# Layer 0's second-mixer projections as three rounded passes

## The chip, the cores and the metric

The kernel runs on one core of a Trainium2 chip (trn2). The metric is the device time of one execution, in microseconds (us). A core has TensorE (PE, with its weight loads as PEld), VectorE (DVE), ScalarE (ACT), GpSimd (POOL) and SyncE (SP), which run side by side and wait for each other by semaphores. SP's queue issues nearly all loads from HBM; they share 16 DMA engines. SBUF is the memory on the chip, PSUM the eight banks that TensorE writes.

## The reference

The model has two blocks with two layers each, on 256 tokens of width 1024. The first block (an mLSTM and neighbourhood mixer, differential attention, memory attention, gated feed-forward layers) is not touched. The second block keeps a second sequence beside x, a context of 256 tokens. Its layer projects both, mixes them in four ways, and ends in a mixture of 16 experts:

```
h = rms_norm_2(x, n1) * (1 + sc1) + sh1
hc = rms_norm_2(xc, n1) * (1 + csc1) + csh1
a_b, a_c, a_h, b_v, b_g, c_q, c_k, c_v, d_q, d_k, d_v = split_proj(h @ w_in)
...
ya = short_conv_mixer(a_b, a_c, a_h, conv_a)
yb = conformer_conv(b_v, b_g, conv_b, conv_b_bias, cln_g, cln_b)
yc = window_attention(apply_rope(q_heads(c_q), cos, sin), ...)
yd = global_attention(apply_rope(rms_norm_2(q_heads(d_q), qn_g), cos, sin), ...)
x_new = x + g1 * (jnp.concatenate([ya, yb, yc, yd], axis=-1) @ w_out)
h2 = rms_norm_2(x_new, n2) * (1 + sc2) + sh2
x_new = x_new + g2 * expert_choice_ffn(h2, router, w_gate, w_up, w_down)
```

The change is in `h @ w_in` and `hc @ w_in` of layer 0: 1024 x 2304 weights, 512 tokens.

## The kernel before

Each engine has one long program, written out by hand in `build`. Sizes: `P` = 128 partitions, `KC` = 8 chunks of the width 1024, `SEQ` = 256 tokens.

**Two ways to multiply.** The first block multiplies by `passes`: weight and data are each kept as a high part, rounded to the type float32r, and a low part, the rest, also rounded. A product is three passes: high by high, low by high, high by low (lines 624, 625, 626 in the profile). Of the weights, ScalarE writes the high part (`split_through`, line 1733) into one of 4 places of `ring_r` ("HI slots") and GpSimd subtracts it from the raw weights, in place (line 1638), chunk by chunk; TensorE waits chunk by chunk (`chunk_split`). Raw weights lie in 7 places, 6 of `ring` and `spare`. The high parts of the data lie in the first two places of the ring (`m_hi`, `x_hi`), the low parts in `xT_r`. The second block multiplies in float32: one instruction, two records in the profile.

**Layer 0 of block two, before.** Weights come in blocks of `IN2_BLOCKS`: b (bv0, bv1, bg0, bg1), d (dq0, dq1, dk0, dv), c (cq0, cq1, ck0, cv), ab (ab0, ab1, ac0, ac1), ah (ah0, ah1), each in two units of 4 chunks. They are loaded into a ring of 12 places in order; the output weights ("out2") and the experts follow in the same ring, each load behind the last reader of the unit 12 places before. TensorE's order: the context half of b (`chunk_half`, L1149), the transposes of the hidden rows (L1165), the other half of b; then block d: queries (`queries`, L1198), dk0 (`chunk`, L1189), dv (`values2`, L1206), gate rows (L1127), the refolded router (L1258, L1261); block c in the same way, with the sums of squares of the query norms (L1217) and the rotations of cq0 and cq1 (L1224); ab0, the rotations of ck0, dq0, dq1, the transposes of the convolution's output (L1235), the rotation of dk0, ab1, the scores of the first two attention units (L824), ac0, ac1. Behind the transposes of the normalised rows (L1285) the attention begins, with ah0 and ah1 behind its first units. Then out2 (L1332), the router and the experts (L1374).

**Beside it.** ScalarE empties the banks (L1765), does the sigmoids of bg (L2135) and the roots of the norms (L2153). VectorE computes half of h from the transposed rows (L2750), the gated input (L2766), a convolution with 31 taps for two chunks (L2771 once and L2773 30 times, each), the norms of dq and dk (L2794, L2800, L2802), the rotations (L2781 to L2784), and then the attention's maxima and sums. GpSimd prepares the gates and the router until 1036 (L1667 to L1691) and does the short convolution behind ah1 (L1699 to L1704).

## Time and profile before

| | |
|---|---|
| median of 3 runs | 2422.28 us (2420.02 to 2424.28) |
| the profiled execution | 2422.65 us, span 2420.8 us |
| TensorE busy | 2184.5 us (90%) |
| VectorE busy | 752.7 us (31%) |
| ScalarE busy | 633.9 us (26%) |
| GpSimd busy | 740.4 us (31%) |
| mean granted TensorE clock | 0.961 |
| HBM read | 633.17 MB |

The times in the rows below are us from the start of the span. A timeline row is a run of like instructions: its start, its length from the first's start to the last's end, engine, line, operation, destination and sources, shape and count; in square brackets the idle time of the engine before it and what ended that. TensorE's records overlap, so the time of one is read from the distance of starts. "PEclk" is the granted clock of TensorE as a share of 2.4 GHz.

### The profile page before, as it was taken

What the parts mean: (1) busy time and instruction counts of PE and PEld (TensorE: products, weight loads), DVE (VectorE), ACT (ScalarE), POOL (GpSimd) and SP (SyncE); (2) the same over time, 40 slices, a digit from 0 to 9 for tenths busy, and PEclk for the clock granted to TensorE, in tenths of its full rate; (3) what the DMA queues carried; (4) which work ended last, traced back from release to release, by engine and by line L of the source; (5) the groups of instructions that cost most, each with busy time, mean ns of one, the idle gap of its engine ahead of it and who ended that gap; (6) DMA issues with size and microseconds to landing.
All of it is one profiled execution on the core that took longest, in us unless ns stands there. A gap on an engine that the chain in (4) does not pass through costs nothing.

```text
span 2420.8 us, 32870 instructions
## 1 busy us (share of the span) xinstructions
PE 2184.5 (90%) x13382; PEld 1350.8 (56%) x13382; DVE 752.7 (31%) x1440; ACT 633.9 (26%) x925; POOL 740.4 (31%) x624
## 2 busy tenths in 40 slices
PE   7998999999799999999999999999889995888885
PEld 7876789878687898865543333333257642222221
DVE  4864220122622212377623222222147420010101
ACT  3544333444544334112512000010022420000001
POOL 7665367897183777710300000000010200000000
PEclk9999999999899999999999999999999998999998
DMA  9433759755157697441215899999962369999997
GB/s 299 140 120 125 261 198 325 236 183 174 36 187 252 209 324 238 149 173 38 84 52 209 347 428 428 429 429 429 423 226 83 127 279 424 427 428 428 429 428 306
DMA packets 151381, 635.98 MB, mean 263 GB/s; under 512 B 7816, under 2 KB 14216, under 8 KB 120920
## 3 DMA queue, kind: packets, MB, share of 16 engines
q1 hardware_dynamic: 148224, 623.78, 66.3%
q0 software_dynamic: 2608, 9.25, 1.4%
q8 instruction: 86, 1.41, 0.2%
q10 hardware_dynamic: 424, 1.22, 0.1%
q14 instruction: 39, 0.32, 0.0%
HBM read 633.17 MB, written 1.05 MB: 262 GB/s over the span
## 4 chain that ended last, share of the span: by engine, by line
PE 65%; DMA 19%; DVE 7%; POOL 4%; ACT 2%; issue 2%; SPq 1%; DVEq 0%; ACTq 0%; POOLq 0%
PE bank L1374 14%; PE bank L624 9%; PE bank L626 9%; PE bank L625 9%; DMA ring<-in_w_gate 8%; DMA ring<-in_w_up 7%; DMA ring<-in_w_down 4%; PE bank L1189 4%; PE bank L1332 3%; POOL ring_r L1638 2%; PE bank L847 2%; PE bank L970 2%; PE bank L1198 2%; PE bank L824 1%; PE bank L1206 1%
## 5 line engine op out<-in xcount | busy, mean ns | idle before, releaser
L1374 PE MATMUL bank<-ring,arena 128*32 128x512 f32 x4424 | 651.5, 625 | 127.0 <-DMA ring<-in_w_gate 54.6
L1638 POOL TENSOR_TENSOR ring_r<-ring,ring_r 128x512 fp32r<-128x512 f32 (+1 forms) x468 | 574.9, 1270 | 294.1 <-ACT ring_r L1733 265.1
L1374 PEld LDWEIGHTS bank<-ring,arena 128*32 128x32 f32 x4424 | 191.5, 114 | 562.3 <-issue 536.4
L624 PE MATMUL bank<-ring_r 128*128 128x256 f32 (+1 forms) x1504 | 463.5, 308 | 13.0 <-POOL ring_r L1638 7.8
L626 PE MATMUL bank<-xT_r,ring_r 128*128 128x256 f32 x1248 | 354.3, 284 | 0.0
L625 PE MATMUL bank<-ring_r 128*128 128x256 f32 x1104 | 312.4, 283 | 0.0
L624 PEld LDWEIGHTS bank<-ring_r 128*128 128x128 f32 x1504 | 289.3, 192 | 35.9 <-issue 16.7
L1733 ACT ACTIVATE ring_r<-ring 128x2048 fp32r<-128x2048 f32 (+1 forms) x119 | 216.7, 1827 | 288.7 <-DMA ring<-in_ffn_w_gu 139.9
L626 PEld LDWEIGHTS bank<-xT_r,ring_r 128*128 128x128 f32 x1248 | 239.6, 192 | 0.0
L625 PEld LDWEIGHTS bank<-ring_r 128*128 128x128 f32 x1104 | 211.6, 192 | 0.7 <-issue 0.5
L1667 POOL TENSOR_TENSOR arena<-const 128x1024 f32<-128x1024 f32 x6 | 12.0, 2002 | 592.0 <-DVEq L2284 522.6
L1765 ACT ACTIVATE arena<-bank 128x512 f32<-128x512 f32 (+1 forms) x144 | 83.6, 581 | 257.1 <-PE bank L836 72.0
L2252 ACT ACTIVATE arena<-bank 128x512 f32<-128x512 f32 x24 | 13.0, 594 | 486.6 <-PE bank L1374 486.6
L2964 DVE TENSOR_TENSOR x<-x,bank 128x512 f32<-128x512 f32 x80 | 52.0, 684 | 218.3 <-PE bank L1451 217.7
L1189 PE MATMUL bank<-xT,ring 128*128 128x512 f32 (+1 forms) x320 | 110.7, 504 | 1.9 <-ACTq L2200 1.9
L1638 POOL TENSOR_TENSOR spare_r<-spare,ring_r 128x512 fp32r<-128x512 f32 x76 | 100.5, 1360 | 12.0 <-ACT ring_r L1733 7.2
L1189 PEld LDWEIGHTS bank<-xT,ring 128*128 128x128 f32 x320 | 63.0, 199 | 44.7 <-issue 37.1
L2939 DVE TENSOR_TENSOR arena<-bank,arena 128x512 f32<-128x512 f32 x24 | 15.5, 686 | 232.6 <-PE bank L1374 232.6
L626 PE MATMUL bank<-ring_r 128*128 128x512 f32 x208 | 84.3, 405 | 0.0
L624 PE MATMUL bank<-ring_r,arena_r 128*128 128x512 f32 (+1 forms) x208 | 79.3, 381 | 2.2 <-POOL ring_r L1638 2.0
L1699 POOL TENSOR_TENSOR arena<-arena 128x512 f32<-128x512 f32 (+1 forms) x4 | 3.8, 950 | 250.6 <-ACTq L1771 250.4
L625 PE MATMUL bank<-ring_r,arena_r 128*128 128x512 f32 (+1 forms) x208 | 78.5, 378 | 0.0
(358 smaller groups left out, 2719.6 us busy)
## 6 DMA issues: line engine op xcount, KB each, us to landing
ring<-in_w_gate SPq DMA_DIRECT2D x52, 2048.0 KB, 17.3
ring<-in_w_up SPq DMA_DIRECT2D x52, 2048.0 KB, 17.3
ring<-in_w_down SPq DMA_DIRECT2D x40, 2048.0 KB, 18.2
ring<-in_ada_w SPq DMA_DIRECT2D x41, 1024.0 KB, 7.5
ring<-in_w_down SPq DMA_DIRECT2D x41, 1024.0 KB, 18.4
ring<-in_ffn_w_gu SPq DMA_DIRECT2D x35, 1024.0 KB, 5.7
ring<-in_w_up SPq DMA_DIRECT2D x18, 1024.0 KB, 8.7
ring<-in_w_gate SPq DMA_DIRECT2D x17, 1024.0 KB, 5.0
```

Of the source, the lines that this page charges most:

```text
L624: pe.matmul(dst, w_hi, v_hi, start=first, stop=False)
L625: pe.matmul(dst, w_lo, v_hi, start=False, stop=False)
L626: return pe.matmul(dst, w_hi, v_lo, start=False, stop=last)
L847: mm = pe.matmul(b[p0:p0 + dv, 256 * i:256 * i + 256], u["v"][kb][:, i * dv:(i + 1) * dv], probsT_of(u)[:, kb, :], start=(kb == 0), stop=( ...
L970: mm = pe.matmul(b[32 * j:32 * j + 32, :], scT[:, UK * h + k, :], ws[j][:, k], start=(h == 0 and k == 0), stop=(h == 1 and k == UK - 1))
L1189: mm = pe.matmul(b[:, 0:n], wb(c)[:, at:at + P], xT[:, c, 0:n], start=(c == 0), stop=(c == KC - 1))
L1332: mm = pe.matmul(b[:, :], src[:, t * P:t * P + P], wb(c), start=(c == 0), stop=(c == KC - 1))
L1374: mm = pe.matmul(dst[nb][CAP * b:CAP * b + CAP, :], src[:, c, CAP * b:CAP * b + CAP], rooms[b % G], start=bi_first, stop=bi_last)
L1638: pool.tensor_tensor(lo[:, c], whole[:, c], hi_of(u)[:, c, 0:n], ALU.subtract).then_inc(*signal("w_lo", (u, c)))
L1733: act.activation(hi_of(u)[:, 0:kc, 0:n_col], room_of(slot)[:, 0:kc, 0:n_col], ACT.Copy).then_inc(*signal("w_hi", u))
L1765: link(act.activation(dst, src, func))
L2964: dve.tensor_tensor(xs, xs, bank[bank_at][:, :], ALU.add).then_inc(m["sum_free"], 1)
```

## The change

Layer 0's projections of block two are done by `passes`. Their weights become units like those of the first block: loaded into the 7 raw places, rounded by ScalarE, subtracted by GpSimd. The data's high part `h_hi` lies in the ring's first two places, its low part `h_lo` in `xT_r`. The values dv and cv are computed transposed, like a query, and turned by four transposes (`turn_values`). The query columns of the weights are reordered on their way in, so that both layers read a query as one block of 128 columns. In block b, TensorE now goes through the chunks outside and the four banks inside. The ring of 12 begins with out2, whose first load waits for the last reader of ah.

```diff
-    first2 = [key[0] for key, _ in units].index("in2")
+    first2 = [key[0] for key, _ in units].index("out2")
...
+        h_hi, h_lo = ring_r[:, MEM_HI:X_HI + 1].rearrange("p s a b -> p (s a b)").rearrange("p (c n) -> p c n", c=KC), xT_r
...
+                def split_chunk(name, wb, at, wait=False):
+
+                    key = ("c", layer, name)
+                    b = open_bank(key, LATE_BANK[name]) if name in LATE_BANK else dense_bank(key)
                     for c in range(KC):
-                        if not first and name == "bv0" and c % 2 == 0:
-                            pe.wait_ge(*after("hT_odd" if c // 2 % 2 else "hT", (layer, 0, c // 2)))
-                        mm = pe.matmul(b[:, SEQ * s:SEQ * s + SEQ], wb(c)[:, at:at + P], xT[:, c, SEQ * s:SEQ * s + SEQ],
-                                       start=(first and c == 0), stop=(not first and c == KC - 1))
-                    return mm
+                        mm = passes(b[:, :], wb(c, at, wait), (h_hi[:, c], h_lo[:, c]), c == 0, c == KC - 1)
+                    mm.then_inc(*filled_now(key))
...
-                    for name, at, b in early:
-                        chunk_half(name, b, wb0, at - IN2_BLOCKS[0][1], 0, False)\
-                            .then_inc(bank_full[fills[("c", layer, name)][0]], 1)
-                        last_fill[0] = full(("c", layer, name))
+                    for c in range(KC):
+                        if c % 2 == 0:
+                            pe.wait_ge(*after("hT_odd", (layer, 0, c // 2)))
+                        for name, at, b in early:
+                            mm = passes(b[:, 0:SEQ], wb0(c, at - IN2_BLOCKS[0][1], False), (h_hi[:, c, 0:SEQ], h_lo[:, c, 0:SEQ]), False, c == KC - 1)
...
+                def turn_values(name):
+
+                    pe.wait_ge(*after("proj", ("vT", name)))
+                    b = dense_bank(("vt", name))
+                    for t in range(4):
+                        mm = pe.transpose(b[:, P * t:P * t + P], qk[:, VT_AT[name], P * t:P * t + P], ident)
...
+            in2_at = place[unit_at[("in2", 0, "b", 0)]]
+            lows(0, in2_at + 2)
...
                 ins.then_inc(*signal("spread", layer))
+                if layer == 0:
+                    lows(in2_at + 2, len(split_units))
...
-                    roots(n0 + 2, follow_blocks(("down", layer, 0), ("down", layer, 1)))
+                    roots(n0 + 2, lambda short: split_through(place[unit_at[("in2", 0, "b", 1)]]))
...
                     norm_rows(0, range(T2))
+                    split_through(place[unit_at[("in2", 0, "d", 1)]])
...
+                if layer == 0:
+                    split_through(place[unit_at[("in2", 0, "c", 1)]])
...
+                values_in("dv")
+                if layer == 0:
+                    split_through(place[unit_at[("in2", 0, "ab", 1)]])
                 squares(("dq0", "dq1"))
                 gate_rows()
...
+                values_in("cv")
+                if layer == 0:
+                    split_through(place[unit_at[("in2", 0, "ah", 1)]])
+                roots(("dk0",))
...
-                    for j in (1, 3):
+                    for j in range(4):
                         key = ("h", layer, 0, j)
-                        dve.wait_ge(*full(key))
+                        dve.wait_ge(*after("hT", (layer, 0, j)))
                         for c in (2 * j, 2 * j + 1):
-                            ins = dve.tensor_scalar(xT[:, c, 0:SEQ], bank_of(key)[:, 256 * (c % 2):256 * (c % 2) + 256], gain[:, 0, c, 0:1],
-                                                    shift(layer, 0)[:, c, 0:1], ALU.mult, ALU.add)
+                            part = bank_of(key)[:, 256 * (c % 2):256 * (c % 2) + 256]
+                            ins = dve.tensor_scalar(part, part, gain[:, 0, c, 0:1], shift(layer, 0)[:, c, 0:1], ALU.mult, ALU.add)
                         link(ins)
+                        both_parts = bank_of(key)[:, :].rearrange("p (a b) -> p a b", a=2)
+                        hi, lo = (v[:, 2 * j:2 * j + 2, 0:SEQ] for v in (h_hi, h_lo))
+                        link(dve.tensor_tensor(lo, both_parts, hi, ALU.subtract))
```

GpSimd, from the end of its preparation of the router to the short convolution, before (L1691 is the end of the preparation, L1699 the start of the convolution):

```order
L1688 TENSOR_TENSOR arena<-router,const 128x128
L1691 TENSOR_TENSOR arena<-arena 128x2x64
L1691 TENSOR_TENSOR arena<-arena 128x2x32
L1691 TENSOR_TENSOR arena<-arena 128x2x16
L1699 TENSOR_TENSOR arena<-arena 128x2x256
L1700 TENSOR_SCALAR arena<-arena,cols 128x512
```

The same place in the changed kernel (L1677 is the subtraction of the high part):

```order
L1736 TENSOR_TENSOR arena<-arena 128x2x64
L1736 TENSOR_TENSOR arena<-arena 128x2x32
L1736 TENSOR_TENSOR arena<-arena 128x2x16
L1677 TENSOR_TENSOR spare_r<-spare,ring_r 128x512 x4
L1677 TENSOR_TENSOR ring_r<-ring,ring_r 128x512 x20
L1677 TENSOR_TENSOR ring_r<-ring,ring_r 128x256 x4
L1677 TENSOR_TENSOR spare_r<-spare,ring_r 128x256 x4
L1746 TENSOR_TENSOR arena<-arena 128x2x256
L1747 TENSOR_SCALAR arena<-arena,cols 128x512
```

The subtractions of blocks d, c, ab and ah stand between the two; those of block b stand before the preparation.

ScalarE, from the root of the rows' norm to the gate rows, before (L1765 empties a bank, L2135 is the sigmoid, L2147 squares):

```order
L2099 ACTIVATE std<-mv 128x2
L2124 ACTIVATE xT<-bank,const,gain 128x256 x4
L1765 ACTIVATE arena<-bank 128x512 x2
L2135 ACT_TABLE_LOAD
L2135 ACTIVATE arena<-bank 128x512 x2
L1765 ACTIVATE arena<-bank 128x512 x3
L1765 ACTIVATE arena<-bank 128x4x128
L2147 ACTIVATE arena<-arena 128x512 x2
L1765 ACTIVATE arena<-bank 128x512 x4
```

The same place in the changed kernel (L1780 is the rounding copy, L1812 empties a bank, L2204 squares):

```order
L2146 ACTIVATE std<-mv 128x2
L1780 ACTIVATE ring_r<-spare 128x2048
L1780 ACTIVATE ring_r<-ring 128x2048
L2172 ACTIVATE ring_r<-bank,const,gain 128x256 x8
L1812 ACTIVATE arena<-bank 128x512 x2
L2181 ACT_TABLE_LOAD
L2181 ACTIVATE arena<-bank 128x512 x2
L1780 ACTIVATE ring_r<-ring 128x2048 x2
L1812 ACTIVATE arena<-bank 128x512 x4
L1780 ACTIVATE ring_r<-ring 128x2048 x2
L2204 ACTIVATE arena<-arena 128x512 x2
L1812 ACTIVATE arena<-bank 128x512 x4
```

Block d is rounded before the hidden rows, block c behind the sigmoids, block ab behind dv and ahead of the squares and the gate rows.

## Rows read from the trace of the kernel before

**Rows 1.** The page's first line

```profile
span 2420.8 us, 32870 instructions
```

**Rows 2.** Timeline of TensorE in the changed stage and behind it

```profile
1019.90 13.97 PE L1149 MATMUL bank<-xT,ring 128*128 128x256 f32 x64
...
1035.60 14.08 PE L1149 MATMUL bank<-xT,ring 128*128 128x256 f32 x64
...
1070.46 7.31 PE L1206 MATMUL bank<-ring,xT 128*128 128x128 f32 x64
...
1098.09 7.03 PE L1189 MATMUL bank<-xT,ring 128*128 128x512 f32 x16
...
1122.86 0.60 PE L1224 MATMUL bank<-arena,const 128*128 128x256 f32 x2
...
1130.25 3.72 PE L824 MATMUL bank<-arena 64*128 64x256 f32 x16
...
1222.98 3.70 PE L1332 MATMUL bank<-ring,arena 128*128 128x512 f32 x8 [0.68 <-DVEq L2284]
...
1309.29 13.05 PE L1374 MATMUL bank<-ring,arena 128*32 128x512 f32 x96 [2.92 <-DVE arena L2932]
```

**Rows 3.** Timeline of TensorE: rounded passes of the first block, 256 and 512 columns

```profile
699.75 0.28 PE L626 MATMUL bank<-xT_r,ring_r 128*128 128x256 f32 x1
...
705.37 0.28 PE L626 MATMUL bank<-xT_r,ring_r 128*128 128x256 f32 x1
...
963.43 0.40 PE L626 MATMUL bank<-ring_r,arena_r 128*128 128x512 f32 x1
...
967.63 0.40 PE L626 MATMUL bank<-ring_r,arena_r 128*128 128x512 f32 x1
```

**Rows 4.** Timeline of VectorE in the changed stage

```profile
1034.79 0.99 DVE L2750 TENSOR_SCALAR xT<-bank,gain,const 128x256 f32<-128x256 f32 x2 [2.64 <-PE bank L1165]
...
1051.96 23.59 DVE L2773 SCALAR_TENSOR_TENSOR arena<-arena,cols 128x512 f32<-128x512 f32 x30
...
1100.10 0.69 DVE L2794 TENSOR_SCALAR arena<-bank 128x512 f32<-128x512 f32 x1 [0.22 <-DVE arena L2773]
...
1109.64 0.75 DVE L2802 SCALAR_TENSOR_TENSOR arena<-arena,cols 128x512 f32<-128x512 f32 x1
1113.59 0.42 DVE L2781 TENSOR_TENSOR arena<-bank,const 128x256 f32<-128x256 f32 x1 [3.20 <-PE bank L1224]
...
1127.69 0.42 DVE L2784 TENSOR_TENSOR arena<-arena 128x256 f32<-128x256 f32 x1
```

**Rows 5.** Timeline of GpSimd around the changed stage

```profile
999.72 10.03 POOL L1638 TENSOR_TENSOR ring_r<-ring,ring_r 128x512 fp32r<-128x512 f32 x8
...
1171.74 1.18 POOL L1699 TENSOR_TENSOR arena<-arena 128x512 f32<-128x512 f32 x1 [135.88 <-ACTq L1771]
```

**Rows 6.** Timelines of GpSimd and VectorE in the first block, near 40 and 80 us

```profile
46.37 5.02 POOL L1638 TENSOR_TENSOR spare_r<-spare,ring_r 128x512 fp32r<-128x512 f32 x4
...
71.53 12.50 POOL L1638 TENSOR_TENSOR ring_r<-ring,ring_r 128x512 fp32r<-128x512 f32 x8 [14.98 <-ACT ring_r L1733]
...
40.90 14.52 DVE L2493 SCALAR_TENSOR_TENSOR arena<-arena,cols 128x256 f32<-128x256 f32 x1
...
80.05 2.83 DVE L2493 SCALAR_TENSOR_TENSOR arena<-arena,cols 128x256 f32<-128x256 f32 x2
...
87.48 2.05 DVE L2493 SCALAR_TENSOR_TENSOR arena<-arena,cols 128x256 f32<-128x256 f32 x4
```

**Rows 7.** Timeline of ScalarE, a rounding copy of the first block

```profile
994.90 1.92 ACT L1733 ACTIVATE ring_r<-ring 128x2048 fp32r<-128x2048 f32 x1 [5.02 <-PE bank L626]
```

**Rows 8.** TensorE behind a pause (timeline), and a window 6 us on (columns as in rows 9)

```profile
807.82 1.97 PE L957 MATMUL bank<-const,x 128*128 128x128 f32 x8 [4.17 <-DVE x L2346]
...
814.00:816.00 2.00, 2.00 (x12) 2.00 (x11) 0.00 (x0) 0.00 (x0) 2.00 (x3) 0.50 0.11 39
```

**Rows 9.** A window of layer 0's experts: PE, PEld, DVE, ACT, POOL busy, PEclk, DMA share, GB/s

```profile
1580.00:1600.00 20.00, 15.76 (x148) 5.27 (x139) 1.29 (x2) 0.00 (x0) 0.00 (x0) 1.00 1.00 427
```

More of the change, by code:

```diff
@@ L1272, in _ @@
                             scores(u)
-                        chunk("ac0", wb, 2 * P)
-                        chunk("ac1", wb, 3 * P)
-                    elif blk == "b" and layer:
+                        gated("ac0", wb, 2 * P)
+                        gated("ac1", wb, 3 * P)
+                        read(("in2", layer, "ab"), 2)
+                    elif blk == "b":
                         for name, at in CHUNKS.items():
@@ L1648, in _, with lows @@
                         .then_inc(*signal("lam_in", 0, 16))
+            def lows(first, last):
+                for i in range(first, last):
+                    low_parts(i, split_units[i])
+            in2_at = place[unit_at[("in2", 0, "b", 0)]]
+            lows(0, in2_at + 2)
             if stop:
```

109 lines of the change are left out of this document (74 added, 35 removed).

## The prediction

> **What bounds the kernel now.** I read the page first, then the timelines of the stage that changes, engine by engine, then the places where VectorE and GpSimd work at once, then the granted clock after a pause of TensorE, and last what happens behind the stage. The profiled execution took 2422.65 us, span 2420.8 [rows 1]; the median of the runs shown is 2422.28, so the sum made against the profile stands 0.4 us above one made against the median.
>
> The changed stage is TensorE's stretch from 1019.9 to about 1171 us. The reader should see in its timeline that no pause worth naming stands before any of its rows [rows 2]: TensorE looks like the bound. A chunk of eight 128x512 products takes 7.03 us, one half of block b (256 columns, 32 products) 13.97, a values block 7.31. VectorE's timeline says how thin that is. It does the 31-tap convolution from 1051.4 to 1099.9, the two query norms until 1110.4, pauses 3.2 us for TensorE's rotation of cq0, and ends the last rotation at 1128.1 [rows 4]. TensorE's last rotation begins at 1122.86 and the scores, which need VectorE's last rotation, at 1130.25 [rows 2]. So two chains of nearly equal length meet at 1130: VectorE has 2.1 us of slack there. GpSimd is idle from 1036 to 1171.7 [rows 5].
>
> Behind the stage, TensorE's experts run from 1309.3 [rows 2] against DMA engines busy the whole time at 427 GB/s [rows 9]. The first group's weights are there before that in both kernels, since the ring's places come free in the stage. So what the stage gains or loses should reach the end at one to one.
>
> **What the change removes.** All layer 0 projections of block two go from float32 products to three rounded passes. The rates come from the first block's rounded products [rows 3]: 48 steps of 256-column passes from 699.75 to 705.37 are 0.117 us each, 18 steps of 512-column passes from 963.43 to 967.63 are 0.233. A half of block b becomes 96 x 0.117 = 11.2 us (before 13.97, saves 2.7), twice. A 512-column chunk becomes 24 x 0.233 = 5.6 us (before 7.03, saves 1.43); there are 12. The two values blocks become 5.6 plus four transposes, about 0.6, which saves 1.1 each. TensorE's own work falls by 5.5 + 17.2 + 2.2 = 25 us. If that were the path, this would be the answer; it isn't.
>
> **What it adds, and where.** ScalarE gets ten rounding copies: 1.9 us for 128x2048 [rows 7], half for ah's two. GpSimd gets 32 subtractions of 128x512 and 8 of half width. Eight of 128x512 took 10.03 us [rows 5], 1.254 each. Block b's 8 fall behind down's, at 1009.8 to 1020, on an engine that waits there; ScalarE rounds b while TensorE works on down. They cost nothing. If they came late, TensorE's first half would start late by as much. Block d's 8 run from 1036 to 1046, where VectorE reads its data from PSUM; nothing. Loads use the first block's raw places, which become free while TensorE works on down, but for ab1, ah0 and ah1, which wait for blocks b and d and still come some 20 us before use. The output weights and experts now wait on the SP queue for block ah, near 1175: 14 MB at 427 GB/s are 33 us, done near 1208, and TensorE needs the first at 1223 [rows 2]. No cost.
>
> Now in order of time. (a) The context half of b ends at 1031.1; the transposes wait for VectorE's rows and end at 1034.2. (b) The hidden rows' low part is now made in two steps: ScalarE 1.0 us, then VectorE 0.99 for two scalings and about 0.7 for a subtraction from a bank [rows 4], with hand-offs. TensorE waits about 2.1 us for the first pair, then needs 2.8 us a pair where VectorE supplies one in 2.0. It ends block b at 1047.5 (before 1049.6). (c) All four banks of b fill together, so ScalarE drains them behind TensorE, with a table load between: last at 1051.0. The convolution starts at 1051.9; before it was 1051.4, half a microsecond ahead of the multiply-adds at 1051.96 [rows 4].
>
> (d) **The term that decides.** ScalarE rounds block c right behind those drains, so GpSimd's 8 subtractions for c start at about 1053; those for ab start at about 1073, when block d's places are read. Both fall inside VectorE's 62 convolution operations. The trace of before has one stretch where the very same kind of operation, a multiply-add with two inputs in SBUF, runs beside the same subtraction: VectorE's pair at 80.05 took 2.83 us, inside GpSimd's row of 8 subtractions; four without GpSimd take 2.05 [rows 6]. That is 1.42 against 0.51 a piece: 0.9 us lost per GpSimd operation, VectorE and GpSimd taking turns. GpSimd's 8 take 12.50 us there, 1.56 each. For twice the columns I keep 0.9, since what is waited for is GpSimd's operation, whose length is the same. 16 x 0.9 = 14.4 us. The convolution ends at 1051.9 + 48.5 + 14.4 = 1114.8 (before 1099.9). Bounds: nothing, if operations slide past each other, and the full 16 x 1.254 = 20.1, if VectorE stands still while GpSimd works, as one operation at 40.90 did for 14.52 us beside 12 subtractions back to back (three rows like the one at 46.37) [rows 6].
>
> The Trainium skill's page "SBUF — State Buffer", section "Who interferes with whom", says that a VectorE instruction with two SBUF inputs contends with a GpSimd instruction that reads SBUF, by an exclusive lock, the other fully blocked. The trace agrees that it contends. Taken to the letter, turns of 1.254 + 0.786 us would lose 1.25 a piece, 5.7 us more in all than the rows' 0.9; that is the second rival below.
>
> (e) Behind the convolution VectorE's chain took 28.2 us, of which 3.2 were the pause for TensorE, which goes [rows 4]. I add 1.5 for ah's 8 half subtractions, which fall on norms and rotations with two SBUF inputs. The last rotation ends at 1114.8 + 25.0 + 1.5 = 1141.3 (before 1128.1).
>
> (f) TensorE has long been ready: it finishes block c near 1103, 10 us before VectorE frees the bank of the dq0 sums that the dk0 sums need, and it pauses again before the rotation of dk0, which waits for its norm until about 1135. Behind that stands ab1, and the scores behind ab1. After a pause of 4.2 us in the trace, with work again from 807.8 on, the granted clock was still 0.50 between 814 and 816 [rows 8]; that is the lower level, 1.2 GHz. ab1 takes 5.6 us at the full and about 9 at the mixed clock, so the scores start between 1141.5 and 1145.3. I take the middle, 1143.5: 13.2 later than before. It is TensorE's queue itself that holds ab1, ac0 and ac1 behind that wait; nothing else can fill it.
>
> (g) After the scores TensorE is the bound again until ah1: ac0, ac1, ah0, ah1 save 4 x 1.43 = 5.7. GpSimd's short convolution starts behind ah1 as before and VectorE waits for it as before. Net 13.2 - 5.7 = 7.5 us later at ah1 and at the end. ScalarE's two splits for ab before the gate rows also delay the refolding by some 3 us; that lies under VectorE's convolution.
>
> **Sum.** 2422.65 + 7.5 = 2430.2; I say 2430.
>
> **The rivals.** First, **GpSimd and VectorE do not disturb each other** (or hardly) in this place: the chain is then 1114.8 - 14.4. For it: of the operations beside GpSimd only those few were measured, at half the width. Then the last rotation ends at about 1125.5, the norm of dk0 at 1119.6; TensorE, with c done at 1103.3, still waits for that norm, does ab1 until 1125.6, starts the scores 4.5 us earlier than before, and gains 5.7 behind: 10 us faster, 2412. It decides from the loss per operation: below about 0.45 us (7.2 us less than mine) the change breaks even, near 2423. Against it: the pair shows the full step, the same row of GpSimd is stretched by a quarter, and one more operation stands still. I give a fifth to a result faster by over 0.2%, 2412 to 2417, and a tenth to the one between.
>
> Second, **VectorE waits out each GpSimd operation whole**: 20.1 instead of 14.4, so 2436. For it the standstill at 40.90; against it, the pair at 80.05, which is the same operation and got its turns. 0.15.
>
> Third, **the clock**: a second and third fall on top, or a fall in the 2.1 us pause before block b's second half. With ab1 wholly at 1.2 GHz (10.2 us) the scores start at 1146.5: 2433. This lies inside my range.
>
> Fourth, that the change **does not do what it says**: if a rounded pass took as long as one of the two records of a float32 product (0.44 us), a chunk would take 24 x 0.44 = 10.5 us instead of 7.03, and the twelve alone would cost 42. The rows of the first block, with the same tiles, leave no room for that; 0.02.
>
> **How the numbers follow.** A measurement of this kernel can tell a difference of about 0.2%, 4.8 us. Forecast and clock rival 0.53, whole waiting 0.15, break-even 0.10, no disturbance 0.20, the rest 0.02. Slower by over 0.2% (above 2427.1) is 0.68, within 0.12, faster 0.20. The forecast's own range is 2425 to 2434. The range given reaches up to the whole waiting with a clock fall and down past break-even to the half of the first rival: 2415 to 2438.
>
> **What would show it.** The convolution's 60 multiply-adds should have a mean above their 0.75 us, about 16 of them 1.6 to 1.7, and the stretch should be 62 to 64 us where it was 48.5. GpSimd's 16 subtractions in it should take longer than 1.25 each. TensorE should pause for VectorE before the dk0 sums (some 10 us) and before the rotation of dk0. Rounded passes should step at 0.117 and 0.233. The prediction is wrong if the convolution stays near 49 us, if TensorE waits for GpSimd instead, or if the experts begin earlier than 1309.3.

## The result: 0.27% slower, and the profile after

The changed kernel takes 2428.98 us (median of 12 runs, 2421.25 to 2440.47), the kernel before it on the same chips 2422.56 us (12 runs, 2414.97 to 2427.34). The ratio is 1.0027 with a 95% interval of 1.0015 to 1.0040, so 6.4 us slower. The profiled execution took 2434.24 us, 11.6 more than the profiled one of before. It is one of the slower of the twelve, and not all of its difference belongs to the change. ScalarE's table loads in the first block, which the change does not touch, show where it fell behind. First the kernel before, then the changed one (timeline of ScalarE, 90 to 240 us):

```profile
97.43 1.28 ACT L1883 ACT_TABLE_LOAD   x1
224.17 1.28 ACT L1785 ACT_TABLE_LOAD   x1
```

```profile
97.95 1.28 ACT L1930 ACT_TABLE_LOAD   x1
229.50 1.28 ACT L1832 ACT_TABLE_LOAD   x1
```

The step from 0.5 to 5.3 us between these rows goes with the granted clock, which was lower in this execution, above all from 139 to 145 us (1.00 before, 0.73 here) and from 169 to 181 us (1.00 before, 0.83 and 0.89 in the two halves here). The stage of the change starts at 1019.90 before [rows 2] and at 1025.85 here, 5.95 later. All times of the stage are therefore compared as distances from block b's first product. The page's first line and the timeline of TensorE in the stage and behind it:

```profile
span 2432.4 us, 32872 instructions
```

```profile
1025.85 0.27 PE L626 MATMUL bank<-ring_r 128*128 128x256 f32 x1
...
1038.19 1.94 PE L1180 MATMUL bank<-const,arena 128*128 128x128 f32 x16 [0.95 <-DVE arena L2801]
...
1041.91 0.38 PE L626 MATMUL bank<-ring_r 128*128 128x256 f32 x1 [1.78 <-DVEq L2349]
...
1123.50 2.04 PE L1235 MATMUL bank<-arena,const 128*128 128x512 f32 x2 [10.70 <-DVEq L2352]
...
1142.49 1.22 PE L1242 MATMUL bank<-arena,const 128*128 128x256 f32 x2 [3.35 <-DVEq L2349]
...
1150.23 3.72 PE L826 MATMUL bank<-arena 64*128 64x256 f32 x16
...
1324.39 13.30 PE L1412 MATMUL bank<-ring,arena 128*32 128x512 f32 x96 [2.91 <-DVE arena L3004]
```

Against [rows 2]: where no pause stood, there are now pauses of 1.8, 10.7 and 3.4 us, each with VectorE as releaser. The scores start 124.4 us behind block b's first product (before 110.4), the experts 298.5 behind it (before 289.4). VectorE and GpSimd in the same stretch (timelines, against [rows 4] and [rows 5]):

```profile
1059.40 0.55 DVE L2843 TENSOR_SCALAR arena<-arena,cols 128x512 f32<-128x512 f32 x1
1059.98 38.07 DVE L2845 SCALAR_TENSOR_TENSOR arena<-arena,cols 128x512 f32<-128x512 f32 x30
...
1098.79 23.59 DVE L2845 SCALAR_TENSOR_TENSOR arena<-arena,cols 128x512 f32<-128x512 f32 x30
1122.60 0.69 DVE L2866 TENSOR_SCALAR arena<-bank 128x512 f32<-128x512 f32 x1 [0.22 <-DVE arena L2845]
...
1147.85 0.43 DVE L2856 TENSOR_TENSOR arena<-arena 128x256 f32<-128x256 f32 x1
```

```profile
1060.44 13.35 POOL L1677 TENSOR_TENSOR ring_r<-ring,ring_r 128x512 fp32r<-128x512 f32 x8 [8.65 <-ACT ring_r L1780]
1080.20 13.37 POOL L1677 TENSOR_TENSOR ring_r<-ring,ring_r 128x512 fp32r<-128x512 f32 x8 [6.40 <-ACT ring_r L1780]
...
1186.52 1.18 POOL L1746 TENSOR_TENSOR arena<-arena 128x512 f32<-128x512 f32 x1 [52.32 <-ACTq L1818]
```

Both of GpSimd's rows of eight subtractions fall into the first chunk's 30 multiply-adds, which take 38.07 us; the second chunk, beside which GpSimd rests, takes the 23.59 of before. GpSimd pays too: 13.35 us for eight where [rows 5] has 10.03. The multiply-adds one by one (one line of the program in the stage, durations in ns as least, median, most), first of the kernel before, then of the changed one:

```profile
L2773 DVE SCALAR_TENSOR_TENSOR arena<-arena,cols x60: 750/752/753, 1052.0 to 1099.1; 128x512 f32<-128x512 f32 x60
```

```profile
L2845 DVE SCALAR_TENSOR_TENSOR arena<-arena,cols x60: 750/752/1673, 1060.0 to 1121.6; 128x512 f32<-128x512 f32 x60
```

Before, all 60 take the same within 3 ns. Now 16 of them, one for each subtraction, take 1.64 to 1.67 us, up to 0.92 more than the median, and the other 44 are untouched. These are the 16 that the prediction asked for. The granted clock in the stage (busy time of PE, PEld, DVE, ACT, POOL, then PEclk, DMA share, GB/s):

```profile
1040.00:1050.00 10.00, 8.22 (x57) 8.09 (x56) 7.00 (x16) 2.67 (x6) 9.77 (x12) 0.83 0.00 0
1115.00:1120.00 5.00, 0.00 (x0) 0.00 (x0) 4.79 (x7) 0.00 (x0) 0.00 (x0) 0.50 0.00 0
...
1125.00:1130.00 5.00, 5.00 (x17) 3.81 (x16) 4.82 (x3) 3.13 (x5) 2.31 (x3) 0.63 0.02 3
1140.00:1145.00 5.00, 2.51 (x6) 2.04 (x7) 4.38 (x8) 0.00 (x0) 0.00 (x0) 0.73 0.00 0
1145.00:1150.00 5.00, 5.00 (x21) 3.89 (x20) 4.13 (x12) 0.00 (x0) 0.00 (x0) 0.93 0.00 0
```

In this execution it falls in or behind each of the three pauses, and once more (0.72 from 1080 to 1090 us) behind a wait of 2.9 us for ScalarE before the refolding. A wholly 0.50 stretch is the lower level, 1.2 GHz.

### The profile page after: what moved, and what is told of

It is laid out like the page before. It is cut to its first block, busy times and chain, and to the rows that moved or that the text cites. A ratio compares the mean times of both kernels' runs of the same rounds, so it can differ in the third digit from the quotient of the medians.

```text
span 2432.4 us, 32872 instructions
## 1 busy us (share of the span) xinstructions
PE 2174.5 (89%) x13342; PEld 1374.6 (57%) x13342; DVE 778.6 (32%) x1456; ACT 653.7 (27%) x941; POOL 793.6 (33%) x664
## 4 chain that ended last, share of the span: by engine, by line
PE 60%; DMA 19%; DVE 11%; POOL 4%; ACT 3%; issue 2%; SPq 1%; DVEq 0%; ACTq 0%; POOLq 0%
PE bank L1412 15%; PE bank L626 9%; PE bank L628 9%; PE bank L627 9%; DMA ring<-in_w_up 8%; DMA ring<-in_w_gate 7%; DMA ring<-in_w_down 3%; PE bank L1370 3%; POOL ring_r L1677 3%; DVE arena L2845 2%; PE bank L1209 2%; PE bank L849 2%; PE bank L972 2%; PE bank L826 1%; PE bank L1489 1%
## 5 line engine op out<-in xcount | busy, mean ns | idle before, releaser
L1677 POOL TENSOR_TENSOR ring_r<-ring,ring_r 128x512 fp32r<-128x512 f32 (+1 forms) x500 | 620.1, 1286 | 349.3 <-ACT ring_r L1780 320.6
L626 PE MATMUL bank<-ring_r 128*128 128x256 f32 (+1 forms) x1680 | 530.2, 316 | 16.1 <-POOL ring_r L1677 8.3
L628 PE MATMUL bank<-xT_r,ring_r 128*128 128x256 f32 (+1 forms) x1424 | 419.4, 294 | 0.0
L627 PE MATMUL bank<-ring_r 128*128 128x256 f32 (+1 forms) x1256 | 368.2, 293 | 0.0
L626 PEld LDWEIGHTS bank<-ring_r 128*128 128x128 f32 x1680 | 325.3, 194 | 45.8 <-issue 18.5
L1780 ACT ACTIVATE ring_r<-ring 128x2048 fp32r<-128x2048 f32 (+1 forms) x127 | 230.8, 1825 | 300.6 <-PE bank L628 144.5
L628 PEld LDWEIGHTS bank<-xT_r,ring_r 128*128 128x128 f32 x1424 | 275.5, 193 | 5.1
L627 PEld LDWEIGHTS bank<-ring_r 128*128 128x128 f32 x1256 | 242.5, 193 | 5.2 <-issue 0.7
L1812 ACT ACTIVATE arena<-bank 128x512 f32<-128x512 f32 (+1 forms) x146 | 84.8, 581 | 238.1 <-PE bank L628 104.4
L1677 POOL TENSOR_TENSOR spare_r<-spare,ring_r 128x512 fp32r<-128x512 f32 (+1 forms) x84 | 108.8, 1333 | 11.9 <-ACT ring_r L1780 7.1
L2845 DVE SCALAR_TENSOR_TENSOR arena<-arena,cols 128x512 f32<-128x512 f32 (+1 forms) x120 | 88.7, 739 | 4.3
L2988 DVE TENSOR_TENSOR arena<-posT,const 128x128 f32<-128x128 f32 (+1 forms) x20 | 6.3, 315 | 220.7 <-PE bank L1499 220.2
L849 PE MATMUL bank<-arena 128*64 128x256 f32 (+1 forms) x272 | 69.2, 392 | 7.6 <-DVEq L2352 7.6
```

What stands on the lines that cost most here:

```text
L626: pe.matmul(dst, w_hi, v_hi, start=first, stop=False)
L627: pe.matmul(dst, w_lo, v_hi, start=False, stop=False)
L628: return pe.matmul(dst, w_hi, v_lo, start=False, stop=last)
L849: mm = pe.matmul(b[p0:p0 + dv, 256 * i:256 * i + 256], u["v"][kb][:, i * dv:(i + 1) * dv], probsT_of(u)[:, kb, :], start=(kb == 0), stop=( ...
L1677: pool.tensor_tensor(lo[:, c], whole[:, c], hi_of(u)[:, c, 0:n], ALU.subtract).then_inc(*signal("w_lo", (u, c)))
L1780: act.activation(hi_of(u)[:, 0:kc, 0:n_col], room_of(slot)[:, 0:kc, 0:n_col], ACT.Copy).then_inc(*signal("w_hi", u))
```

## The experiments

One table for all. "Convolution" is from its first multiply to the end of the last multiply-add (in the four kernels that begin with "pairs" it holds the second gated product as well: 1.8 us in the first of them, 0.8 in the others). "To the scores" and "stage" are from block b's first product to the scores and to GpSimd's short convolution. These come from one profiled execution each. In the rows "changed", "bank sum" and "ab1 ahead" the granted clock fell behind the short pause in block b (called the dip below), so that their convolution starts 33.6 to 33.7 us behind the first product; in the five others with the same code in block b it did not fall, and the start is at 32.0. So 1.6 to 1.7 us of these three stages is not the edit's. The ratio is an estimate over all runs against the kernel before on the same chip, with its 95% interval, where the kernel was timed more than once; it can differ by some 0.1% from the quotient of two medians. One more kernel, with the 16 subtractions cut to one column each, has no measurement.

| kernel | convolution | to the scores | stage | ratio |
|---|---|---|---|---|
| before | 48.5 | 110.4 | 151.8 | |
| changed | 63.0 | 124.4 | 160.7 | 1.0027 (1.0015 to 1.0040) |
| bank sum | 49.3 | 110.7 | 147.0 | 0.9967 (0.9946 to 0.9989) |
| before, bank sum | 49.3 | 110.4 | 151.9 | 1.0017 (0.9998 to 1.0036) |
| halves | 59.7 | 120.5 | 156.8 | |
| quarters | 53.2 | 111.5 | 148.9 | |
| whole units | 65.4 | 125.2 | 161.5 | |
| one input | 51.9 | 113.0 | 149.2 | |
| filled pause | 63.0 | 121.3 | 158.7 | |
| ab1 ahead | 63.0 | 126.7 | 167.7 | |
| pairs | 63.6 | 117.1 | 154.4 | 0.9998 (0.9981 to 1.0015) |
| pairs, combined | 50.1 | 106.2 | 142.5 | 0.9950 (0.9931 to 0.9970) |
| pairs, combined, ab1 ahead | 50.1 | 108.0 | 149.1 | 0.9985 (0.9968 to 1.0002) |
| pairs, combined, ab1 ahead, bank free | 50.2 | 103.3 | 144.0 | 0.9953 (0.9929 to 0.9976) |

**The convolution's sum in PSUM.** This takes one of the two SBUF inputs away from VectorE's multiply-adds and leaves GpSimd's work as it is.

```diff
-                    link(dve.tensor_scalar(y, u_pad[...], ...))
+                    acc = y if layer else bank[6 + i][:, :].rearrange("p (s k) -> p s k", k=SEQ)
+                    link(dve.tensor_scalar(acc, u_pad[...], ...))
                     for j in range(1, CONV_B):
-                        link(dve.scalar_tensor_tensor(y, u_pad[...], ..., y, ALU.mult, ALU.add))
+                        link(dve.scalar_tensor_tensor(y if j == CONV_B - 1 else acc, u_pad[...], ..., acc, ALU.mult, ALU.add))
```

> The changed kernel, with the running sum of layer 0's 31-tap convolution kept in PSUM (banks 6 and 7, free until the rotations); only the last multiply-add of each chunk writes SBUF. Each multiply-add then has one SBUF input. Theory A (two engines take turns for what they share when VectorE reads two tensors from SBUF): the 16 subtractions no longer disturb; GpSimd's 8 take 10.0 us again (13.4 in the changed kernel) and the 60 multiply-adds some 0.70 us each, so the stretch is 44 to 46 us instead of 63.0; TensorE then sets the scores, and the time falls by 16 to 20 us from the changed kernel, to about 2411. Theory B (GpSimd's access to SBUF disturbs every VectorE operation that touches SBUF): the stretch stays above 55 us and the time above 2420. Theory C (VectorE is not slowed by GpSimd at all, but by TensorE's or ScalarE's traffic): stays at 60 or more.

The line of the multiply-adds by its single durations, then GpSimd's two rows in its timeline:

```profile
L2846 DVE SCALAR_TENSOR_TENSOR bank<-arena,cols,bank x58: 756/756/757, 1056.5 to 1103.3; 128x512 f32<-128x512 f32 x58
```

```profile
1056.66 10.08 POOL L1677 TENSOR_TENSOR ring_r<-ring,ring_r 128x512 fp32r<-128x512 f32 x8 [8.85 <-ACT ring_r L1780]
1076.35 9.90 POOL L1677 TENSOR_TENSOR ring_r<-ring,ring_r 128x512 fp32r<-128x512 f32 x8 [9.61 <-ACT ring_r L1780]
```

The same 16 subtractions, at the same place beside the same multiply-adds, and neither engine feels the other: 58 durations within 1 ns, GpSimd back at its undisturbed 10 us. Theories B and C fall. The edit changes two things at once for 58 of the multiply-adds, the second input and the place of the output. The last multiply-add of the first chunk separates them: it reads one tensor from SBUF and writes SBUF, it falls into GpSimd's second row, and it takes 0.75 us as ever (timeline of VectorE):

```profile
1079.43 0.75 DVE L2846 SCALAR_TENSOR_TENSOR arena<-arena,cols,bank 128x512 f32<-128x512 f32 x1
```

So for the multiply-add the disturbance hangs on the second SBUF input. This does not hold for every operation of VectorE. In the kernel "pairs" further down, the first multiply of the second chunk (a `tensor_scalar`, which reads one tensor from SBUF and writes SBUF) falls into a row of GpSimd and takes 1.28 us where it takes 0.55 otherwise (timelines of GpSimd and VectorE):

```profile
1074.72 12.88 POOL L1678 TENSOR_TENSOR ring_r<-ring,ring_r 128x512 fp32r<-128x512 f32 x8 [8.20 <-ACT ring_r L1781]
...
1085.18 1.28 DVE L2848 TENSOR_SCALAR arena<-arena,cols 128x512 f32<-128x512 f32 x1 [0.15 <-DVE arena L2852]
```

With its output in a bank it takes 0.81 us beside GpSimd (at 1080.33 in the bank sum) and without. The Trainium skill's page "SBUF — State Buffer", section "Who interferes with whom", says that a VectorE instruction with at most one SBUF input does not contend with GpSimd outside VectorE's two-port modes; the multiply-adds agree, and no run here shows which mode the first multiply ran in.

Theory A holds, but my gain was too large. A step takes 0.79 us and not 0.70, the convolution 49.3 us and not 44 to 46, and the time fell to 2418.69 us, not to 2411: TensorE still waits 2.9 us for ScalarE before the refolding, 2.0 and 3.4 before rotations.

**The same in the kernel before.**

> The kernel before the change, with the convolution's running sum in PSUM as in the run with the bank sum. GpSimd is idle beside that convolution. If the bank sum gains only by taking GpSimd out of VectorE's way, nothing changes: the convolution takes 49 to 50 us instead of 48.5 (0.79 a step was measured), inside VectorE's slack of 2.1 us, the stage from block b's first product to GpSimd's short convolution stays within 1.5 us of 151.8 and the time within 0.2% of the kernel before. If it is faster by more than 0.2%, part of the gain of the run with the bank sum has nothing to do with this change.

Stage 151.9 against 151.8, and an interval that holds no change. The bank sum by itself gains nothing; what it gained was the disturbance that the change had brought.

**The subtractions cut finer and coarser.** Three kernels do the same subtractions for c and ab in pieces of another size. The diff is that of the halves (`parts` is 2) and the quarters (4); in whole units one operation covers all four chunks, `lo[:, 0:kc]`.

```diff
                 for c in range(kc):
-                    pool.tensor_tensor(lo[:, c], whole[:, c], hi_of(u)[:, c, 0:n], ALU.subtract).then_inc(...)
+                    for a in range(parts):
+                        part = slice(n // parts * a, n // parts * (a + 1))
+                        ins = pool.tensor_tensor(lo[:, c, part], whole[:, c, part], hi_of(u)[:, c, part], ALU.subtract)
+                    ins.then_inc(...)
```

> The changed kernel, with each of the 16 subtractions for c and ab done in two of half the width (0.73 us each where they are undisturbed, so 23.4 us of GpSimd's own work instead of 20.1). If the loss is one price per operation, 0.9 us, the convolution takes 48.5 + 32 x 0.9 = 77 us. If it goes by GpSimd's busy time (0.72 us lost per us), 48.5 + 23.4 x 0.72 = 65.3 us. If VectorE waits out each operation whole, 48.5 + 32 x 0.73 = 72.

> The changed kernel, with the 4 subtractions of each unit for c and ab done as one of 128x2048 (some 5 us each), 4 operations instead of 16. If the loss is one price per operation, 0.9 us, the convolution takes 48.5 + 3.6 = 52 us. If it goes by GpSimd's busy time, 63 as in the changed kernel. If VectorE stands still while GpSimd works, 48.5 + 4 x 5 = 68.5 us, and single multiply-adds of 5 to 6 us show in the trace.

> The changed kernel, with each of the 16 subtractions for c and ab in four of a quarter width (about 0.47 us each if undisturbed, by the step from 1.25 at 512 columns to 0.73 at 256). Whole, whole in halves and whole units gave a loss per GpSimd operation of about 0.9, 0.35 and 4.2 us at lengths of 1.25, 0.73 and 4.87. Theory (turns of one operation each, of which 0.38 us overlaps: the loss is the operation's length less 0.38): 64 x 0.09 = 6 us, the convolution 54 to 55 us, GpSimd's operations some 0.87 apart. Rival (the loss goes by GpSimd's busy time, 64 x 0.47 x 0.72): 70 us. Rival (one price per operation, as the halves had, 0.35): 71 us.

The line of the multiply-adds by its single durations, in the halves, the quarters and the whole units:

```profile
L2849 DVE SCALAR_TENSOR_TENSOR arena<-arena,cols x60: 751/1098/1115, 1053.5 to 1111.9; 128x512 f32<-128x512 f32 x60
```

```profile
L2849 DVE SCALAR_TENSOR_TENSOR arena<-arena,cols x60: 752/832/841, 1054.4 to 1106.1; 128x512 f32<-128x512 f32 x60
```

```profile
L2853 DVE SCALAR_TENSOR_TENSOR arena<-arena,cols x60: 752/752/4998, 1054.3 to 1118.4; 128x512 f32<-128x512 f32 x60
```

GpSimd's rows in the timelines of the same three:

```profile
1053.98 18.06 POOL L1680 TENSOR_TENSOR ring_r<-ring,ring_r 128x256 fp32r<-128x256 f32 x16 [7.10 <-ACT ring_r L1784]
```

```profile
1054.83 53.70 POOL L1680 TENSOR_TENSOR ring_r<-ring,ring_r 128x128 fp32r<-128x128 f32 x64 [7.10 <-ACT ring_r L1784]
```

```profile
1054.85 9.73 POOL L1679 TENSOR_TENSOR ring_r<-ring,ring_r 128x2048 fp32r<-128x2048 f32 x2 [7.12 <-ACT ring_r L1788]
```

All three forecasts for the halves were too high: 59.7 us came out where 65, 72 and 77 stood. For the whole units 65.4 lies between "by GpSimd's busy time" (63) and "stands still" (68.5), and four multiply-adds of 4.9 to 5.0 us are the sign that the latter had given. Neither "one price per operation" nor "by GpSimd's busy time" fits the set. What fits came out of these two and was on record before the quarters ran: the engines take turns, one operation each, and some 0.38 us of each turn overlaps. A multiply-add then loses the length of GpSimd's operation less 0.38. The 0.38 comes out of the first three rows, so only the last row tests it:

| GpSimd's operation | its length alone | length less 0.38 | loss measured (longest or median less 752 ns) |
|---|---|---|---|
| 128x2048 | 4.87 (measured beside) | 4.49 | 4.25 |
| 128x512 | 1.25 [rows 5] | 0.87 | 0.92 |
| 128x256 | 0.73 | 0.35 | 0.35 |
| 128x128 | 0.47 (extrapolated) | 0.09 | 0.08 |

GpSimd loses by the same rule: VectorE's 0.786 less 0.38 is 0.41, and its steps are 1.67 for 1.25 (whole), 1.13 for 0.73 (halves). The 4.87 was measured with VectorE at work beside it, so by the same rule some 0.41 of it is GpSimd's own loss; 4.46 less 0.38 is 4.08, against 4.25 measured. For quarters the convolution was forecast at 54 to 55 us and took 53.2.

The same section of that page of the Trainium skill, "SBUF — State Buffer", says that whoever issues first has the shared ports for the whole instruction and the other is fully blocked; by the letter a multiply-add beside a subtraction of 1.25 us would lose 1.25. The runs show 0.92, and for the quarters nearly nothing.

The rule holds for these multiply-adds and not everywhere. [rows 6] has one multiply-add of 14.52 us beside 12 subtractions that go on at 1.25 us each, and the changed kernel shows the same place again (timelines of VectorE and GpSimd):

```profile
38.90 19.02 DVE L2558 SCALAR_TENSOR_TENSOR arena<-arena,cols 128x256 f32<-128x256 f32 x4
...
46.42 5.02 POOL L1677 TENSOR_TENSOR spare_r<-spare,ring_r 128x512 fp32r<-128x512 f32 x4
```

With turns of one operation each, VectorE would have had its turn a dozen times there. What decides between turns and a standstill no run took up; it stays open.

**GpSimd with one input.** The 16 subtractions become `tensor_scalar(lo, whole, 0.0, None, ALU.mult)`, which leaves out the low parts of the weights of blocks c and ab.

> The changed kernel, with GpSimd's 16 subtractions for c and ab replaced by products of one tensor with 0, so that GpSimd reads one tensor from SBUF instead of two; the low parts of the weights of blocks c and ab are left out by this. Theory (it is VectorE's two SBUF inputs that matter, and any GpSimd operation on SBUF takes its turn): the loss per operation is again its length less 0.38; at 1.2 to 1.6 us each that is 13 to 20 us, the convolution 61 to 69. Rival (only GpSimd operations with two inputs disturb): the convolution takes 48.5 to 50.

The multiply-adds by their single durations, and GpSimd's first row in its timeline:

```profile
L2850 DVE SCALAR_TENSOR_TENSOR arena<-arena,cols x60: 750/752/981, 1053.1 to 1103.7; 128x512 f32<-128x512 f32 x60
```

```profile
1053.58 14.24 POOL L1679 TENSOR_SCALAR ring_r<-ring 128x512 fp32r<-128x512 f32 x8 [7.12 <-ACT ring_r L1785]
```

My theory was wrong here: 51.9 us, not 61 to 69. These operations are longer than the subtractions (1.78 us a step against 1.25), and yet a multiply-add loses 0.23 us at most. With one input on GpSimd's side only a small loss stays. Whether that is the number of inputs or the kind of operation was not tried apart.

**The clock.** The filled pause has eleven float32 products into a bank that is free, in front of the dk0 sums.

```diff
+                            if layer == 0:
+                                pe.wait_ge(bank_free[6], filled[6])
+                                for _ in range(11):
+                                    pe.matmul(bank[6][:, :], con("ones"), con("winmask"), start=True, stop=True)
                             square_sums2(("dk0",))
```

> The changed kernel with 11 float32 products of 512 columns into a free bank just before the sums of dk0, where TensorE waited 10.7 us; they take 9.7. If the clock's fall in that pause costs time, the products behind it run at the full clock and the scores start 2 us or more earlier than the 124.4 us behind block b's first product. If VectorE's chain hides it, ab0 ends some 2 us earlier, the granted clock is 1.00 from 1120 to 1135, and the scores start within 0.7 us of before, since the pause of 3.4 us before the rotation of dk0 and the fall behind it stay.

Block b starts at 1017.38 here, so the former pause of 10.7 us would lie from 1104.3 to 1115.0. TensorE in that place (timeline, and a window of the filled stretch with the columns as above):

```profile
1113.49 1.10 PE L1235 MATMUL bank<-arena,const 128*128 128x512 f32 x2 [1.59 <-DVEq L2356]
```

```profile
1104.00:1113.00 9.00, 7.90 (x19) 3.23 (x17) 8.42 (x12) 0.00 (x0) 0.00 (x0) 1.00 0.00 0
```

A wait of 1.6 us is left of the pause. The clock stayed at 1.00 in it and behind it until 1125 us, and fell later, to 0.76 between 1125 and 1130, in the short waits for the rotations. The scores start 3.1 us earlier, but 1.5 of these have nothing to do with the filling: the convolution starts 32.0 us behind block b's first product, against 33.55 in the profiled execution of the changed kernel, whose clock was 0.83 from 1040 to 1050 us, in block b. From the convolution's end to the scores it is 26.3 us against 27.8. So by these single executions the fall in the long pause costs 1.5 us at the scores. Neither side of the expectation is met cleanly.

**ab1 ahead.** `split_chunk("ab1", wb, P)` moves up, directly behind ab0.

> The changed kernel with the same one edit, ab1 directly behind ab0. Step (f) of the prediction said that TensorE's queue holds ab1 behind the rotation of dk0 and that its clock falls there. If so, ab1 leaves the end of the chain and the scores start at VectorE's last rotation, 122.4 us behind block b's first product instead of 124.4; the convolution stays at 62 to 64. Rival (VectorE's chain hangs on a rotation that comes later now): the scores start later than 124.4.

Timeline of TensorE, the scores:

```profile
1150.14 7.19 PE L826 MATMUL bank<-arena 64*128 64x256 f32 x16 [3.73 <-DVEq L2351]
```

This made it worse: the scores start at 126.7 us, as the rival had it, and the stage takes 167.7. ab1 waits 5.0 us for its bank, which holds cv's turned values and which ScalarE empties only behind the root of dk0. With ab1 gone from the end of the chain, TensorE waits 3.7 us for VectorE right in front of the scores, which then take 7.19 us instead of 3.72, with a granted clock of 0.50 from 1150 to 1160 us. I had looked at pauses, not at the bank.

**Pairs.** Block b's second half goes through bv0 and bg0 first, then bv1 and bg1; ScalarE and VectorE follow in that order, and the second gated product stands inside the convolution.

```diff
-                    for c in range(KC):
...
-                        for name, at, b in early:
...
+                    for pair in (early[0::2], early[1::2]):
+                        for c in range(KC):
...
+                            for name, at, b in pair:
```

> The changed kernel with block b's second half by pairs alone (bv0 and bg0 first; the convolution of the first chunk starts behind them). Its sum stays in SBUF, so GpSimd still disturbs it. If VectorE's chain sets the stage, all of it moves: the convolution starts 26 us behind block b's first product instead of 33.5, still takes 62 to 64 us, and the stage shrinks from 160.7 us to 153 or 154; the time is about 2422. Rival (the late start is not on the path, since TensorE waits for other things too): the stage stays above 158.

The convolution starts 27.1 us behind the first product (4.9 less than the 32.0 without the dip), the stage takes 154.4. The time is not 2422 as expected but 2427.08, which is that of the kernel before on this chip (2426.03 us, ratio 0.9998) where the changed kernel has 1.0027: VectorE's late start was on the path.

**Combined.** Bank sum, pairs, and the rounding of block ab behind the refolding.

> The changed kernel with three edits: the convolution's running sum in PSUM (as in the run with the bank sum); block b's second half by pairs, bv0 and bg0 first, with VectorE's first product behind them and its second product in the tenth step of the convolution; ScalarE's rounding of block ab behind the refolding instead of ahead of the gate rows. With the bank sum alone TensorE still waited 3.4 us before the rotation of dk0, 2.0 before the three other rotations and 2.9 before the refolding. Theory A (these waits are VectorE's late start and ScalarE's order): the convolution starts 7 us earlier in the stage, the three waits go, TensorE pays 1.4 us more in block b, and the stage from block b's first product to GpSimd's short convolution falls from 147.0 us to about 140; the time is about 2411, below the kernel before (2422 to 2424) by 0.4 to 0.6%. Rival: TensorE's waits only move to another place and the stage stays at 146 to 148, 2418.

2416.12 us (six runs, 2413.21 to 2417.45) against 2426.03 for the kernel before on the same chip: 0.5% faster than before, and with it faster than the changed kernel. The stage is 142.5 us, not 140. TensorE still waits 2.5 us before the rotation of dk0 and 2.5 before the three others, and then runs slowly (a window, columns as above):

```profile
1115.00:1120.00 5.00, 3.50 (x8) 2.83 (x9) 4.23 (x10) 0.00 (x0) 0.00 (x0) 0.50 0.00 0
```

> The combined kernel with one edit more: ab1 is computed directly behind ab0, ahead of the rotations of ck0, dq0, dq1, the convolution's transposes and the rotation of dk0. In the combined kernel TensorE waited 2.5 us for each of two groups of those, its granted clock fell to 0.50 between 1115 and 1120 us, and ab1 took 8.3 us of the 5.6 it needs. Theory: ab1 fills these pauses, the scores wait for VectorE's last rotation instead of ab1 and start some 3 us earlier, the stage from block b's first product to GpSimd's short convolution falls from 142.5 to 139 or 140, and the time by some 3 us, to 0.6 to 0.7% below the kernel before. Rival: the clock falls in other small pauses, and the stage stays at 142 to 143.

> The combined kernel with ab1 directly behind ab0, as in the run before, and with ScalarE emptying the bank of cv's turned values ahead of the root of dk0 instead of behind it. With the order alone TensorE waited 5.05 us for ScalarE ahead of ab1, since ab1's bank is the one that holds cv's turned values and ScalarE sat in front of the root of dk0, waiting for VectorE; the stage took 149.1 us. Theory: that bank is now free 15 us earlier, ab1 fills the pauses, the scores start at VectorE's last rotation some 3 us earlier than in the combined kernel, and the stage takes 139 to 140 us instead of 142.5; the time is 0.5 to 0.7% below the kernel before. Rival (the pause ahead of the scores returns there, since VectorE ends its chain when TensorE is already waiting, and the clock falls): the stage takes 142 to 144 and nothing is gained over the combined kernel.

The first of these two, with ab1 ahead, ran into the bank (5.05 us behind ScalarE) and gave most of the gain back, 0.9985. With the bank emptied earlier the scores do start 2.9 us earlier (103.3), as forecast, but the rival was right. The scores in TensorE's timeline, and a window behind their start:

```profile
1121.77 7.19 PE L826 MATMUL bank<-arena 64*128 64x256 f32 x16 [5.20 <-DVEq L2353]
```

```profile
1125.00:1130.00 5.00, 5.00 (x13) 3.47 (x12) 4.22 (x10) 1.25 (x1) 0.00 (x0) 0.50 0.00 0
```

The waits came together as one pause of 5.2 us just before the scores, the clock was at 0.50 behind it, and the scores and the first passes of ac0 paid for it; from 1131 us on the passes step at 0.233 again. In the three kernels with 3.7 to 5.2 us of pause right before the scores (ab1 ahead, and the last two) the scores take 7.19 us and the rest of the stage from their start 40.8 to 41.1; in all other versions of the changed kernel it is 36.3 to 37.4. The stage took 144.0 us and the time cannot be told from that of the combined kernel: 2413.62 us against 2423.58, ratio 0.9953 against 0.9950.

## Why the prediction was right

The forecast was 2430.0 us, 7.5 more than the profiled execution of before; measured were 6.4 more in the medians and, in the profiled stage alone, 8.8 at the short convolution and 9.1 at the experts. Without the clock's dip in block b (step c) the 8.8 would be 7.3. By its steps, all as distances from block b's first product:

- **(a)** The transposes were to end at 14.3 and ended at 14.3.
- **(b), (c)** The wait for the first low part was to be 2.1 us and was 1.8. The convolution was to start at 32.0. It starts at 33.55 in the profiled execution and at 32.0 in five of the experiments that share this code (halves, quarters, whole units, one input, filled pause), at 33.7 in two (bank sum, ab1 ahead). The granted clock fell in block b in those three executions and in none of the five: the 1.55 is this dip, which the third rival had named.
- **(d)** The term that decides: 16 x 0.9 = 14.4 us, convolution 62.9. Measured 14.5 and 63.0. That the loss per operation does not depend on VectorE's width, read from one pair at half the width, was the risky part. The 16 durations of 1.64 to 1.67 us bear it out, and the bank sum shows that they hang on GpSimd. I had said "what is waited for is GpSimd's operation"; more exactly it is that operation less 0.38 us. Both rows of [rows 6] are of the same line, L2493; that the pair and not the standstill of 14.52 us would be the pattern had nothing but the pair itself behind it, and to that extent it was luck.
- **(e)** 26.5 us from the convolution's end to the last rotation's end; measured 25.9. Two norms took 1.12 and 1.09 us instead of 0.75, beside ah's subtractions.
- **(f)** Pauses of "some 10 us" before the dk0 sums (10.7) and again before the rotation of dk0 (3.4), with the clock low behind them; the scores at 123.6, measured 124.4. ab1 took some 7.1 us where the range was 5.6 to 9. That nothing else can fill the second pause was too quickly said: ab1 can, but its bank is not free.
- **(g)** Behind the scores 5.7 us were to come back; the short convolution is 8.8 late where the scores are 14.0 late, so 5.2 came back. ScalarE's late gate rows cost TensorE 2.9 us before the refolding, hidden under the convolution as said.

That a gain or loss of the stage reaches the end at one to one can't be read from two profiled executions: 15.1 us of difference at the experts are 11.6 in the span. But from the experts to the end the fourteen profiled kernels, whose code is the same there, took anything from 1103.6 to 1112.0 us, and even the two versions of the kernel before differ by 2.1. The 3.5 us lie within that scatter, so nothing here says that the change moved anything behind the stage. The 6.4 us of the medians are known to within 3.6 and 9.7 us (the interval 1.0015 to 1.0040). The forecast's 7.5 lies inside; that it is only 1.1 us off is luck.

The rivals, by the runs. **No disturbance** was made real by the bank sum: 4.8 us faster in the stage (0.33% in time) and not the 10 us that I had given it. By that rival the scores would have started at 105.9; they start at 110.7. Of these 4.9 us the dip in block b is 1.7 and the bank sum's slower convolution 0.8; the rest is that I had counted TensorE's savings as if it would not wait for rotations. The mechanism was right, its size was not. **The point of break-even** was put at a loss of 0.45 us per operation, 7.2 in all: the quarters lose 4.7 us with a stage of 148.9, the halves 11.2 with 156.8, and a line between them (one execution each) meets the 151.8 of before at 7.1 us. **Whole waiting** is not what happens to these operations, though it nearly is beside 128x2048 (4.25 of at most 4.87 us), and the standstill of [rows 6] remains. **The clock** took its part in (b) and (f). That the change does not do what it says is ruled out: rounded passes step at 0.117 us in block b, and TensorE's busy time fell by 10.0 us (2184.5 to 2174.5), at a lower mean clock (0.957 for 0.961).

## What to carry to other kernels

Before giving GpSimd work "in its idle time", look at what VectorE does at that time: here 20 us of hidden subtractions cost 14.5 us on the longest chain, and the 25 us of work taken from TensorE could not make up for it, since TensorE then merely waited. Where both engines must read two tensors from SBUF, put VectorE's running sum into a free PSUM bank, or cut GpSimd's operations short, and then look at the single durations again. When the bound moves from one engine to another, the order of the first stage decides next: let the data that starts the long chain be ready first. And a pause of TensorE right ahead of dense work cost more here than shorter ones ahead of small work.

## What was not expected of the hardware

- A multiply-add whose running sum lies in PSUM is no faster than one in SBUF: 756 against 752 ns, and the first multiply of a chunk, from SBUF to a bank, takes 0.81 us instead of 0.55.
- The loss in the turns is the other's operation less about 0.38 us, on both sides, so that operations of a quarter width (an estimated 0.47 us alone) cost the neighbour next to nothing (0.08 us each).
- A `tensor_scalar` of VectorE with one SBUF input was disturbed all the same: 1.28 us instead of 0.55 beside GpSimd.
- A one-input GpSimd operation of 1.78 us a step disturbs less (0.23 us at most) than a two-input one of 0.73 (0.35).
- One pause of 5.2 us right before the scores cost 4.5 us behind their start, more than the 2.9 that their earlier start had gained (one profiled execution each): in the last kernel the granted clock was 0.75, 0.50 and 0.50 in the three windows from 1115 to 1130 us, over the scores and the start of ac0. In the combined kernel, with two groups of shorter waits, it was 0.72, 0.50 and 0.76 from 1110 to 1125, over transposes and ab1, and 1.00 from there on.
